# Stage boundaries of a two-layer decoder step: a weight chunk's low part behind the second join, and the output projection's last mean square inside the next stage

**Profiler page.** One profiled execution on the slowest core, in us unless ns is written; L12 is line 12 of the kernel. 1 busy time (PEld: TensorE's weight loads), 2 busy tenths in 40 slices (PEclk: granted clock), 3 DMA queues, 4 the chain that ended last, 5 costly groups with the idle time before them and its releaser, 6 DMA issues.

```text
span 2440.2 us, 43030 instructions
## 1 busy us (share of the span) xinstructions
PE 2357.8 (97%) x18914; PEld 2261.0 (93%) x18914; DVE 1165.0 (48%) x1911; ACT 831.1 (34%) x1347; POOL 21.5 (1%) x34
## 2 busy tenths in 40 slices
PE   7999999999899999999899999999998999999997
PEld 7999999998579999999899999999885799999996
DVE  4333434766457333334763333266555563333346
ACT  4222223342445222223542222244324442222243
POOL 0000000001000000000000000000000000000000
PEclk9999999999999999999999999999899999999998
DMA  4222233221752222333222222322218422223321
GB/s 147 88 89 90 91 96 97 87 65 65 268 194 79 89 92 86 96 96 95 76 81 92 86 86 88 102 74 94 76 48 307 152 84 90 86 86 104 95 87 55
DMA packets 74473, 247.54 MB, mean 101 GB/s; under 512 B 14424, under 2 KB 16736, under 8 KB 74336
## 3 DMA queue, kind: packets, MB, share of 16 engines
q1 hardware_dynamic: 74336, 245.59, 31.0%
HBM read 238.68 MB, written 6.88 MB: 101 GB/s over the span
## 4 chain that ended last, share of the span: by engine, by line
PE 90%; DVE 5%; DMA 2%; ACT 2%; issue 0%; SPq 0%; DVEq 0%; ACTq 0%
PE psum L542 72%; PE psum L559 8%; PE psum L895 2%; DMA raw<-in_weights 1%; DVE wl L1564 1%; PE psum L959 1%; PE psum L993 1%; DMA kv<-in_kc 1%; DVE x L1598 1%; DMA out_m<-mo 1%; PE psum L931 1%; PE psum L919 1%; PE psum L906 1%; PE psum L670 0%; PE psum L742 0%
## 5 line engine op out<-in xcount | busy, mean ns | idle before, releaser
L542 PE MATMUL psum<-xh,wh 128*128 128x272 f32 x3472 | 729.1, 291 | 5.6 <-DVE z L1762 2.7
L1143 ACT CAST wh<-raw 128x1024 fp32r<-128x1024 f32 (+2 forms) x364 | 373.6, 1029 | 1025.6 <-PE psum L542 931.4
L542 PE MATMUL psum<-xh,wl 128*128 128x272 f32 x3472 | 719.9, 289 | 0.0
L542 PE MATMUL psum<-xl,wh 128*128 128x272 f32 x3472 | 717.4, 288 | 0.0
L1564 DVE TENSOR_TENSOR wl<-raw,wh 128x1024 fp32r<-128x1024 f32 (+2 forms) x364 | 435.9, 1199 | 296.3 <-ACT wh L1143 295.4
L542 PEld LDWEIGHTS psum<-xh,wh 128*128 128x128 f32 x3472 | 547.2, 189 | 16.1 <-issue 8.6
L542 PEld LDWEIGHTS psum<-xl,wh 128*128 128x128 f32 x3472 | 547.0, 189 | 0.0
L542 PEld LDWEIGHTS psum<-xh,wl 128*128 128x128 f32 x3472 | 543.7, 189 | 0.0
L542 PE MATMUL psum<-hh,wl 128*128 128x272 f32 x1232 | 255.0, 288 | 0.0
L542 PE MATMUL psum<-hh,wh 128*128 128x272 f32 x1232 | 254.7, 288 | 0.0
L542 PE MATMUL psum<-hl,wh 128*128 128x272 f32 x1232 | 254.0, 288 | 0.0
(11 more groups left out here) (278 smaller groups left out, 2169.6 us busy)
## 6 DMA issues: line engine op xcount, KB each, us to landing
raw<-in_weights SPq DMA_DIRECT2D x340, 512.0 KB, 3.5
kv<-in_kc SPq DMA_DIRECT2D x32, 672.0 KB, 7.9
kv<-in_vc SPq DMA_DIRECT2D x32, 672.0 KB, 6.7
raw<-in_weights SPq DMA_DIRECT2D x16, 320.0 KB, 4.9
raw<-in_weights SPq DMA_DIRECT2D x8, 384.0 KB, 5.7
x<-in_x SPq DMA_DIRECT2D x4, 544.0 KB, 7.2
out_x<-x SPq DMA_DIRECT2D x8, 272.0 KB, 2.1
out_v<-z SPq DMA_DIRECT2D x2, 816.0 KB, 4.3
```

Of the source, the lines that this page charges most:

```text
L542: ins = pe.matmul(T(t)[:, h, :], w, r[:, h, :], start=first and n == 0, stop=last and n == 2)
L1143: act.copy(wh[:, G % RING, 0:n], raw[:, G % 2, 0:n]).then_inc(hi.sem, 1)
```

**Old kernel.**

- time, median of 3 runs: 2442.87 us (2433.92 to 2444.23)
- span of the profiled execution: 2440.2 us
- PE busy: 2357.8 us (97%)
- DVE (VectorE) busy: 1165.0 us (48%)
- ACT (ScalarE) busy: 831.1 us (34%)
- chain that ended last, by engine: PE 90%, DVE 5%, DMA 2%, ACT 2%

**Computes.**

```python
f1 = _swiglu(_rms(x, w['g_f1_pre']), w['w_f1_gate'], w['w_f1_up'], w['w_f1_down'])
x = x + 0.5 * _rms(f1, w['g_f1_post'])
ymix, st = _token_mixing(_rms(x, w['g_mix_pre']), w, cache)   # ends in ... @ w['w_out']
x = x + _rms(ymix, w['g_mix_post'])
f2 = _swiglu(_rms(x, w['g_f2_pre']), w['w_f2_gate'], w['w_f2_up'], w['w_f2_down'])
x = x + 0.5 * _rms(f2, w['g_f2_post'])
gate = jax.nn.sigmoid(_rms(x, w['g_ple_pre']) @ w['w_ple_gate'])
x = x + _rms(gate * (pe.astype(x.dtype) @ w['w_ple_proj']), w['g_ple_post'])

def _rms(x, g):
    y = x * lax.rsqrt(jnp.mean(jnp.square(x), axis=-1, keepdims=True) + EPS)
    return y * g
```

**Change tried.** At all four kinds of boundary the low part of the fourth weight chunk of the next stage moves from ahead of VectorE's join of the second token half to behind it. At the output projection the mean square of the second half leaves the end of the projection for the next stage's first tiles (ahead of the sixth input tile), and the last two evictions and the adds of squares stand between pieces of the first join. In the embedding stage the wait for the projection's last tile is split: each of the first tiles waits for its own PSUM bank.

```diff
--- before.py
+++ after.py
@@ -576,16 +576,18 @@
                     ins = pe.matmul(x_stat[:, q, :], ones, four[:, q, :], start=True, stop=True)
                 ins.then_inc(xstat_done.sem, 1)
 
-            def first_tiles(L, q, G, hq, m=None, copied=None):
+            def first_tiles(L, q, G, hq, m=None, copied=None, stat_k=3, bank_free={}):
 
                 for h in range(2):
                     for k in range(KT):
-                        if h == 0 and k == 3 and m is not None:
+                        if h == 0 and k == stat_k and m is not None:
                             y_mean_square(L, m, 1)
                         pe.wait_ge(nl_ready.sem, nl_ready.at(L, q + h * KT + k + 1))
                         for t in range(3):
                             if h == 0 and k == 0:
                                 pe.wait_ge(lo.sem, G + t + 1)
+                                if t in bank_free:
+                                    pe.wait_ge(pj_ready.sem, pj_ready.at(L, bank_free[t]))
                             ins = half_block(t, G + t, k, xh[:, k], xl[:, k], h, k == 0, k == KT - 1)
                             if h and k == KT - 1:
                                 ins.then_inc(used.sem, 1)
@@ -600,7 +602,7 @@
 
             def gate_up(L, s):
                 G = L * X_ALL + (X_F1, X_F2)[s]
-                first_tiles(L, (N_F1, N_F2)[s], G, (0, 2)[s], copied=2 * s)
+                first_tiles(L, (N_F1, N_F2)[s], G, (0, 2)[s], (None, 1)[s], 2 * s, stat_k=5)
                 n = s * FT
                 for j in range(4):
                     if j == 0:
@@ -1080,7 +1082,6 @@
                             ins.then_inc(tail_done.sem, 1)
                         if h and d == 5:
                             y_mean_square(L, 1, 0)
-                y_mean_square(L, 1, 1)
 
             for L in range(DEPTH):
                 steps = Steps(pe, pe_steps, L)
@@ -1114,8 +1115,7 @@
                     ins.then_inc((used if d % 4 == 3 else pj_done).sem, 1)
                     if d == 1:
                         y_mean_square(L, 2, 1)
-                pe.wait_ge(pj_ready.sem, pj_ready.at(L, KT))
-                first_tiles(L, N_PLE, G + X_PG, 3)
+                first_tiles(L, N_PLE, G + X_PG, 3, bank_free={1: KT - 1, 2: KT})
                 for d in range(4, KT):
                     pe.wait_ge(pg_ready.sem, pg_ready.at(L, d - 3))
                     if d < KT - 1:
@@ -1216,16 +1216,17 @@
                         split(G + d // 2 + RING)
                 for d in range(4, KT):
                     half_square(L, 1, d, Y_OUT, 0)
+                split(G + 2 + RING)
+                post_rstd(L, 1, 0)
                 half_square(L, 1, 4, Y_OUT, 1)
                 half_square(L, 1, 5, Y_OUT, 1)
-                post_rstd(L, 1, 0)
-                split(G + 2 + RING)
+                enter(L, 2, L, 1, 0, range(3))
                 half_square(L, 1, 6, Y_OUT, 1)
-                enter(L, 2, L, 1, 0, [0])
+                enter(L, 2, L, 1, 0, [3])
                 half_square(L, 1, 7, Y_OUT, 1)
-                enter(L, 2, L, 1, 0, [1, 2])
+                enter(L, 2, L, 1, 0, range(4, 7))
                 post_rstd(L, 1, 1)
-                enter(L, 2, L, 1, 0, range(3, KT))
+                enter(L, 2, L, 1, 0, [7])
                 split(G + 3 + RING)
                 enter(L, 2, L, 1, 1, range(KT))
 
@@ -1687,21 +1688,26 @@
                         weight_lo(L * X_ALL + X_F2)
                 to_f2 = (L, N_F2, G_F2PRE)
                 g = pc2[:, L, G_MIXPOST:G_MIXPOST + 8]
-                for h in range(2):
-                    for d in range(4, KT):
-                        if h and d == KT - 1:
-                            join(L, 1, Y_OUT, g, 0, [0], *to_f2)
-                        evac(d, h)
-                        if d > 4:
-                            add_square(L, 1, d - 1, h)
-                        elif h == 0:
-                            add_square(L, 1, 3)
-                            weight_lo(L * X_ALL + X_F2 + 1)
-                join(L, 1, Y_OUT, g, 0, [1], *to_f2)
+                evac(4, 0)
+                add_square(L, 1, 3)
+                weight_lo(L * X_ALL + X_F2 + 1)
+                for d in range(5, KT):
+                    evac(d, 0)
+                    add_square(L, 1, d - 1, 0)
+                evac(4, 1)
+                evac(5, 1)
                 weight_lo(L * X_ALL + X_F2 + 2)
-                join(L, 1, Y_OUT, g, 0, range(2, KT), *to_f2)
+                join(L, 1, Y_OUT, g, 0, range(3), *to_f2)
+                evac(6, 1)
+                add_square(L, 1, 4, 1)
+                join(L, 1, Y_OUT, g, 0, [3], *to_f2)
+                evac(7, 1)
+                add_square(L, 1, 5, 1)
+                join(L, 1, Y_OUT, g, 0, [4], *to_f2)
+                add_square(L, 1, 6, 1)
+                join(L, 1, Y_OUT, g, 0, range(5, KT), *to_f2)
+                join(L, 1, Y_OUT, g, 1, range(KT), *to_f2)
                 weight_lo(L * X_ALL + X_F2 + 3)
-                join(L, 1, Y_OUT, g, 1, range(KT), *to_f2)
 
             def prepare():
 
@@ -2158,8 +2164,8 @@
                 join(L, 0, Y_FF, g, 0, [2, 3], *to_mix)
                 last_half(L, 0, Y_FF, G + X_D1, 1)
                 join(L, 0, Y_FF, g, 0, range(4, KT), *to_mix)
+                join(L, 0, Y_FF, g, 1, range(KT), *to_mix)
                 weight_lo(c + 2)
-                join(L, 0, Y_FF, g, 1, range(KT), *to_mix)
                 x_squares(L, 1, G + X_IN + RING)
                 mix_vector(L)
                 out_a(L)
@@ -2182,8 +2188,8 @@
                 join(L, 2, Y_FF, g, 0, [5, 6], *to_ple)
                 weight_lo(c + 3)
                 join(L, 2, Y_FF, g, 0, [7], *to_ple)
+                join(L, 2, Y_FF, g, 1, range(KT), *to_ple)
                 weight_lo(c + 4)
-                join(L, 2, Y_FF, g, 1, range(KT), *to_ple)
                 x_squares(L, 3, G + X_PG + RING)
                 def gated(d):
                     ve.wait_ge(sg_ready.sem, sg_ready.at(L, d + 1))
@@ -2223,10 +2229,9 @@
                 last_gated(1)
                 to_f1 = (L + 1, N_F1, G_F1PRE) if L + 1 < DEPTH else ()
                 g = pc2[:, L, G_PLEPOST:G_PLEPOST + 8]
-                join(L, 3, Y_Z, g, 0, range(5), *to_f1)
+                join(L, 3, Y_Z, g, 0, range(KT), *to_f1)
+                join(L, 3, Y_Z, g, 1, range(KT), *to_f1)
                 weight_lo(G + X_PG + KT - 1 + RING)
-                join(L, 3, Y_Z, g, 0, range(5, KT), *to_f1)
-                join(L, 3, Y_Z, g, 1, range(KT), *to_f1)
                 steps.end()
```

**After the run.** The kernel needs nearly the same time, 0.45% less.

The changed kernel takes 2429.16 us (2425.11 to 2434.3, 12 runs) against 2440.09 us (2433.9 to 2444.23, 12 runs) for the kernel before: ratio 0.9955, 95% interval 0.9946 to 0.9964, or 11.0 us with an interval of 8.8 to 13.2 us. The profiled execution went from 2440.2 to 2431.6 us. The work is the same, only its order is not: PE has 18914 matmuls and 2359.1 us busy after, where before it had 2357.8.

A forecast was written before the change was run, and what follows sets the result against it. TensorE, 97% busy, was taken to bound the kernel, leaving only its idle time at stage boundaries. Savings of 2 x (1.6 + 2 + 0.5) + 1 = 9 us of 2443 gave 2434 us, 8 in 10 between 2426 and 2442.

The forecast's parts named there:

- The main cause: Between VectorE's two joins: moving the fourth chunk's low part out of TensorE's gap there saves about 2 us.
- After the first FFN: Boundary from first FFN to mixing: about 1.6 us saved in each layer.
- The term of 0.4 us: Low part now delays the sum of squares by 1.2 us, which gives back some 0.4 us.
- At the output projection: Boundary to second FFN: 2 us saved a layer, 1.2 us for the gap and half of 1.5 us of clock.
- The first join's later end: Output projection: evictions and adds between pieces, and ScalarE's root before the last x tile, end it up to 1 us later.
- Ahead of the embedding gate: TensorE is covered by the projection; only about 0.5 us a layer goes, from the split wait on the banks.
- After the embedding: Boundary from embedding to next layer: about 1 us saved, once.
- The other side: Landing buffer held some 10 us longer; weight waits of 2 to 3 us at seven boundaries: 2450 us; no separate chance given.

**Why the prediction was right.**

The forecast was 2434 us with a range of 2426 to 2442, from a sum of 9 us saved. The kernel took 2429.16 us, 11.0 us less than before by the ratio (8.8 to 13.2). Of the 4.8 us between forecast and result, 2.8 us lie in the start: the kernel before had 2442.87 us over three executions, from which I subtracted, and has 2440.09 over twelve. The profiled boundaries sum to 9.9 us; a boundary is counted from its first mean square to the mean square of the next stage's input. That 9.9 comes so near to 9 is in part luck: three terms were too small, by 0.8, 0.3 and 0.4 us over both layers, and one was too large by 0.8 us or more. The mechanism held at the two boundaries that bring most of the gain, and one step was wrong.

- **The main cause**, as forecast, is the low part of one weight chunk, which VectorE made between its two joins while TensorE stood. In the kernel before it cost 1.23 us and the wait for its cast 0.76 us, and TensorE waited 2.11 us at that place at the output projection and 1.97 us after the first FFN. With this low part alone moved behind the second join the kernel took 2425.5 us, ratio 0.9946 (0.9922 to 0.9969); with all the rest of the change but this low part put back it took 2440.73 us, ratio 1.0007 (0.9991 to 1.0022).
- **After the first FFN** I counted 1.6 us a layer: a 2.0 us gap less 0.4 us, because the sum of squares of x now follows the low part. It measured 1.99 us (33.46 to 31.47). The term of 0.4 us was mis-sized: it is nothing. VectorE's last sum of squares is done at 441.96 us, and TensorE comes to need it at 443.01 us, so the delay lies in slack.
- **At the output projection** I counted 2 us a layer, 1.2 of gap and 0.75 of clock. It measured 2.17 us (34.03 to 31.85 in layer 0): 0.96 us because TensorE begins the second token half sooner, and 1.21 us because the second half's 72 matmuls ran at the full clock (10.74 to 9.53 us). The gap was slightly over-counted. For the clock I had taken a cost of 1.5 us and an even chance that it goes away: the cost was smaller, 1.21 us, and it went away in both layers. That the two errors partly cancel is luck.
- **The first join's later end**, forecast as up to 1 us, measured 1.03 us: it ends 15.58 us after the first mean square, and 14.55 before. Of the two causes that I named, the evictions and adds between its pieces and ScalarE's reciprocal root ahead of the last tile's high part, the root is the one. With root and high part exchanged alone in the changed kernel, and the evictions left where they are, the first join ended at 13.98 us and the boundary fell from 31.85 to 31.03 us. That the first join starts sooner was right, by 0.47 us (2.48 us after the first mean square, 2.95 before), but brought nothing. The Trainium skill, TensorE: Matmul & The Clock Gate, section "Architectural detail: the array is 16× 32×32, not 1× 128×128", states that ScalarE and VectorE take their queues strictly in order; the trace agrees: the cast whose input was ready at 751.96 us began behind the root at 753.60, and VectorE waited 1.76 us for it.
- **Ahead of the embedding gate** I counted 0.5 us a layer; it measured 0.68 (43.79 to 43.11), all of it from the wait split by bank. The kernel with the low part moved and the old wait left in place measured 43.79 us, and the one with the wait split and the low part not moved 43.11 us.
- **After the embedding** I counted 1 us; it measured 0.18, and the step is wrong. I took the low part in the middle of the first join as if TensorE waited for it. But once TensorE had begun the first tiles it waited for no xl, in the kernel before as in all others: the 144 matmuls of both halves took 21.00 us before and 20.73 after, and between 20.80 and 21.00 us in three kernels of the experiments. So VectorE's time was not on the path. TensorE comes out of waits of 2.30 and 2.50 us there, and its clock is 0.50 in the first 3.5 us of the stage and 0.67 in the next 4, before the change; this is likely why it stays behind VectorE, but was not tried by itself. The 0.18 us is no effect that can be told from chance: the boundary measured 33.20 and 33.16 us in kernels with the low part in the first join, and 33.02, 33.12 and 33.36 us in those with it behind the second.
- **The other side**, that the late low part holds its landing buffer longer and late loads cost 2 to 3 us at each boundary, did not come. The stretches between the boundaries that hold the FFNs are 368.93 and 368.94 us in both kernels, and TensorE's waits for a low part are the same (5.2 us once and 1.0 us over two).

The profiled boundaries explain 9.9 us. The other 1.1 us lies within the interval; the mixing stage alone varied between 288.8 and 300.1 us a layer over five profiled executions. The granted clock goes with it in part: it was 0.99 in the layers of 288.8 and 290.2 us and 0.96 in that of 300.1, but also 0.96 in one of 291.0. Why it varies was not tried.

**What to carry to other kernels.**

Where an engine feeds another in two passes, look at what else it does between the passes: 1.2 us of work that was needed only 13 us later (at the output projection done at 751.3 us, used from 764.4) cost TensorE about 2 us of standing at two of the four kinds of boundary, and another 1.2 us where its clock fell. At the other two it cost nothing, because TensorE did not wait for the second pass there: check for a wait at the place itself before counting a gain. Try the smallest part of a rearrangement alone before keeping the whole: here one moved line gave 3.2 us at the output projection, and the rearrangement beside it took 1.0 us of that back, 0.8 us of it by the place of the root on ScalarE. The wait for the second mean square, 1.6 us, which the rearrangement was to remove, came back as a wait of 1.64 us for the first xl. In a queue that is worked in order, put what the running pass waits for ahead of what only the next pass needs.

**What was not expected of the hardware.**

After the first FFN the same 1.97 us gap, in the same code, was followed by a full clock in the kernel before (boundary 33.46 us) and by a granted clock of 0.67 for 4 us in the changed kernel with the low parts put back (34.76 us), in both layers of each. So beside the standing itself a gap of this size cost 1.3 us or nothing. The two levels behind the mean of 0.67 are 1.2 and 2.4 GHz. After the 2.11 us gap at the output projection it fell in both layers, after 0.86 us in neither. There is one profiled execution of each kernel, so these counts are small; but the mean granted clock of one and the same kernel, the one before, also varied over 19 executions, from 0.985 (2439.89 and 2446.62 us) to 0.991 (2431.58 us). The Trainium skill, TensorE: Matmul & The Clock Gate, section "Part 1: The HAM clock gate", states that the gate watches how busy TensorE is in a window that runs free of the kernel, so that the point at which it switches differs between runs; by that rule the two outcomes of one gap are what one would see, and the trace agrees in that they differ, but no run here shows the window itself.
